# Borders between stages rebuilt in a two-block transformer kernel on one core

### What does this kernel compute?

```python
def rms_norm(x, w):
    xf = x.astype(jnp.float32)
    y = xf * lax.rsqrt(jnp.mean(xf * xf, axis=-1, keepdims=True) + EPS)
    return (y * w.astype(jnp.float32)).astype(x.dtype)
...
    for i in range(DEPTH):
        h = rms_norm(x, norm_mix_w[i])
        mem_n = rms_norm(mem, mem_norm_w[i])
        ...
        mo = memory_attention(qm.reshape(B, S, MEM_HEADS, HEAD_DIM), mem_n, mem_w_kv[i])
        x = x + jnp.concatenate([mix, mo], axis=-1) @ w_out[i]
        x = x + conv_glu(rms_norm(x, norm_ffn_w[i]), ffn_w_up[i], ffn_conv_w[i], ffn_conv_b[i], ffn_w_down[i])
    return rms_norm(x, final_norm_w)
...
def modulate(x, g, shift, scale):
    return rms_norm_2(x, g) * (1 + scale) + shift
...
def half_ffn(x, g, shift, scale, gate, w13, w2):
    return x + 0.5 * gate * swiglu(modulate(x, g, shift, scale), w13, w2)
```

### What was edited?

The ring gets four raw slots and three high parts, and a low part is written over its raw slot, so that a raw slot is loaded again only when its products are done. VectorE subtracts the first half of a low part and GpSimd the second. The modulation loads go from GpSimd's queue to SyncE's, between the weights. At a plain border the first two up slots are multiplied block by block, and the squares of the finished blocks are summed during the last down slot, whose blocks come in the order of `ORDER`. The norms MEM1, CTX0, FINAL, TOK0 and CTX1 are made step by step beside the up slots of the feed-forward before (`beside`), with their squares folded by GpSimd, and four norms get a second place for their parts (`XHB`, `XLB`, `XLC`). Feed-forwards use three banks for up products instead of four, and the first product of a sum opens its bank in place of a matmul with zeros.

```diff
-RAW = 3
-PAIRS = 2
-R = 6
+RAW = 4
+HIGHS = 3
+BANKS = 3
...
+SECOND = (MIX0, MEM1, CTX0, CTX1)
+BESIDE = (MEM1, CTX0, FINAL, TOK0, CTX1)
+AFTER = (FFN0, MIX1, FFN1, TOK1, TOK2, ODD0, ODD1, ODD2)
+ORDER = (0, 2, 4, 6, 1, 3, 5, 7)
...
-    high = sbuf("high", [PAIRS, TILES * P], F32R)
-    low = sbuf("low", [PAIRS, TILES * P], F32R)
+    low = nc.alloc_sbuf_tensor_at("low", [P, RAW, TILES * P], F32R, offset=nc.sbuf_base - RAW * TILES * P * 4)
+    high = sbuf("high", [HIGHS, TILES * P], F32R)
...
+        def modulation_loads(n):
+            if n not in MODULATION_LOADS:
+                return
+            f, first, last = MODULATION_LOADS[n]
+            if first == 0:
+                sy.wait_ge(x_added, added({0: "out0", 4: "out_a"}.get(f, "out1")))
+            for u in range(first, last):
+                q = MOD_FIRST[f] + u
+                if q >= MODS:
+                    sy.wait_ge(mod_used, q - MODS + 1)
+                sy.dma_start(MRING[:, q % MODS, :], src["wmod"][MODULATION[f][1] + u, :, :]
+                             ).then_inc(mod_arrived[q % MODS], 16)
...
-            sy.wait_ge(slots_split, n - RAW + 1)
+            sy.wait_ge(slots_used, n - RAW + 1)
             fill(n)
+            if n == RAW:
+                load("cst", cst[:, 2 * P:NCST], src["cst"][:, 2 * P:NCST])
+            if n == RAW + 2:
+                load("tab", tab[0:BUCKETS, :], src["tab"])
+                load("onehot", onehot[0:BUCKETS + 1, :], src["onehot"])
+            modulation_loads(n - RAW)
...
+        def split_back(end):
+            cols = slice(TILES * P // 2, TILES * P)
+            for n in range(next_slot[0], min(end, NSLOT)):
+                gp.wait_ge(halves_rounded, 2 * n + 1)
+                gp.tensor_tensor(low[:, n % RAW, cols], raw[:, n % RAW, cols], high[:, n % HIGHS, cols].bitcast(F32),
+                                 ALU.subtract).then_inc(back_split, 1)
+            next_slot[0] = end
+        def fold(norm, i):
+            done = (DK - 1) * BESIDE.index(norm) + i - 1
+            gp.wait_ge(squared, DK * norm + i + 1)
+            if done:
+                gp.wait_ge(squares_folded, done)
+            gp.tensor_tensor(SQ[:, ORDER[0], :], SQ[:, ORDER[0], :], SQ[:, ORDER[i], :], ALU.add
+                             ).then_inc(squares_folded, 1)
+        def fold_beside(norm, f):
+            for j in range(3, 10):
+                split_back(up_slot(f, j) + 4)
+                fold(norm, j - 2)
+        def fold_pairs(norm, f, first):
+            for j in range(first, first + 4):
+                split_back(up_slot(f, j) + 4)
+                for i in range(max(2 * (j - first), 1), 2 * (j - first) + 2):
+                    fold(norm, i)
...
+        def two_slots(n, banks, norm):
+            slot_ready(n + 1)
+            for k in range(DK):
+                xh, xl = x_parts(norm, k)
+                te.wait_ge(x_high, split_base(norm) + k + 1)
+                for s in range(2):
+                    hi, lo = tiles_of(n + s)
+                    for b in range(2):
+                        out = banks[s][:, b * S:(b + 1) * S]
+                        mm(out, hi[:, b * DK + k, :], xh, k == 0 and b == 0, False, skip_group_check=True)
+                        mm(out, lo[:, b * DK + k, :], xh, False, False, skip_group_check=True)
+                te.wait_ge(x_low, split_base(norm) + k + 1)
+                for s in range(2):
+                    hi, _ = tiles_of(n + s)
+                    for b in range(2):
+                        last = mm(banks[s][:, b * S:(b + 1) * S], hi[:, b * DK + k, :], xl, False, k == DK - 1,
+                                  skip_group_check=True)
+                    if k == DK - 1:
+                        last.then_inc(slots_used, 1)
...
+        def folded_sums(norm):
+            te.wait_ge(squares_folded, (DK - 1) * (BESIDE.index(norm) + 1))
+            add_square(norm, ORDER[0], True, True)
+        def pair_sums(norm, pair):
+            te.wait_ge(squares_paired, 3 * AFTER.index(norm) + pair + 1)
+            add_square(norm, ORDER[2 * pair + 1], pair == 0, False)
...
-        def last_down(n, source):
-            for m in range(DK):
+        def last_down(n, source, norm, name):
+            for at, m in enumerate(ORDER):
+                if m % 2:
+                    te.wait_ge(x_added, added(name, at - 3))
                 for kk in range(2):
                     last = mm3(acc_block(m), n, kk * DK + m, *source(kk), False, True, skip_group_check=True)
-                if m % 2 and m < DK - 1:
-                    last.then_inc(sums_paired, 1)
-            last.then_inc(slots_used, 1)
-        def out_projection(name, n, order):
-            open_sums()
+                last.then_inc(block_summed if at < DK - 1 else slots_used, 1)
+                if norm is not None and at in (5, 6):
+                    pair_sums(norm, at - 5)
+            if norm is not None:
+                pair_sums(norm, 2)
+                for k in (DK - 2, DK - 1):
+                    te.wait_ge(squared, DK * norm + k + 1)
+                    add_square(norm, ORDER[k], False, k == DK - 1)
...
+            def bank(j):
+                return WRK[:, j % BANKS, :]
             def up(j):
-                n = up_slot(f, j)
-                bank = WRK[:, j % 4, :]
-                if j >= 4:
-                    te.wait_ge(hid_low, FB * f + j - 3)
-                slot_products(n, bank, norm if j == 0 else None)
+                if j >= BANKS:
+                    te.wait_ge(hid_low, FB * f + j - BANKS + 1)
+                slot_products(up_slot(f, j), bank(j), norm, j == 0)
+                beside(j)
...
+            if norm in SECOND or norm == TOK0:
+                up(0)
+                up(1)
+            else:
+                two_slots(up_slot(f, 0), (bank(0), bank(1)), norm)
+                beside(0)
+                beside(1)
             te.wait_ge(*before_down)
-            open_sums()
-            if early is not None:
-                early()
...
-        def split_high(n, halves=(0, 1)):
+        def split_high(n):
             if n >= NSLOT:
                 return
             w = TILES * P // 2
-            for half in halves:
+            ac.wait_ge(arrived[n % RAW], 16 * (n // RAW + 1))
+            if n >= HIGHS:
+                ac.wait_ge(slots_used, n - HIGHS + 1)
+            for half in (1, 0):
                 cols = slice(half * w, (half + 1) * w)
-                if half == 0:
-                    ac.wait_ge(arrived[n % RAW], 16 * (n // RAW + 1))
-                    if n >= PAIRS:
-                        ac.wait_ge(slots_used, n - PAIRS + 1)
-                ac.activation(high[:, n % PAIRS, cols], raw[:, n % RAW, cols], ACT.Copy).then_inc(halves_rounded, 1)
-        def squares(source, before=()):
-            for k in range(DK):
-                if before:
-                    ac.wait_ge(*before[k])
-                ac.activation(SQ[:, k, :], source[:, k, :], ACT.Square).then_inc(squared, 1)
-        def root(norm, dst=RINV):
+                ac.activation(high[:, n % HIGHS, cols], raw[:, n % RAW, cols], ACT.Copy).then_inc(halves_rounded, 1)
...
+        def normed_input(norm, name):
+            for at, k in enumerate(ORDER):
+                square(X, k, x_added, added(name, at + 1))
+            root(norm)
+            for k in range(DK):
+                high_part(norm, k)
...
+        def beside_norm(norm, source, j, *before):
+            if 2 <= j < 10:
+                square(source, ORDER[j - 2], *before)
+            if j == 12:
+                root(norm)
+            if 12 <= j < 20:
+                high_part(norm, j - 12, SQ)
...
-        def split_low(n, halves=(0, 1)):
+        def split_low(n):
             if n >= NSLOT:
                 return
-            w = TILES * P // 2
-            for half in halves:
-                cols = slice(half * w, (half + 1) * w)
-                ve.wait_ge(halves_rounded, 2 * n + 1 + half)
-                last = ve.tensor_tensor(low[:, n % PAIRS, cols], raw[:, n % RAW, cols],
-                                        high[:, n % PAIRS, cols].bitcast(F32), ALU.subtract)
-            if 1 in halves:
-                last.then_inc(slots_split, 1)
-        def pairs(norm):
-            for p in range(4):
-                ve.wait_ge(squared, DK * norm + 2 * p + 2)
-                ve.tensor_tensor(SQ[:, 2 * p + 1, :], SQ[:, 2 * p, :], SQ[:, 2 * p + 1, :], ALU.add).then_inc(paired, 1)
-        def inverse(norm, dst=RINV):
+            cols = slice(0, TILES * P // 2)
+            ve.wait_ge(halves_rounded, 2 * n + 2)
+            ve.tensor_tensor(low[:, n % RAW, cols], raw[:, n % RAW, cols], high[:, n % HIGHS, cols].bitcast(F32),
+                             ALU.subtract).then_inc(front_split, 1)
...
+            if j == 12:
+                inverse(norm)
+            if 12 <= j < 20:
+                scale_block(j - 12, SQ, source, gain)
+            if 13 <= j < 21:
```

(217 more changed lines are left out.)

421 lines of the change are left out of this document (200 added, 221 removed).

### What did one profiled run look like?

One profiled execution on the slowest core, in us unless ns is written; L12 is line 12 of the kernel. 1 busy time (PEld: TensorE's weight loads), 2 busy tenths in 40 slices (PEclk: granted clock), 3 DMA queues, 4 the chain that ended last, 5 costly groups with the idle time before them and its releaser, 6 DMA issues.

```text
span 2471.3 us, 38698 instructions
## 1 busy us (share of the span) xinstructions
PE 2221.5 (90%) x16834; PEld 2117.2 (86%) x16846; DVE 1490.3 (60%) x2120; ACT 1024.4 (41%) x1566; POOL 114.4 (5%) x205
## 2 busy tenths in 40 slices
PE   7985987999896889998999999867999899988999
PEld 7974976899896678997999999836999799877999
DVE  6834643788744237887777777643666655534454
ACT  5540013544544235444444444424444444533443
POOL 0000000011000000110111011020000000000000
PEclk9986988999997789998999999969999899988999
DMA  6520002688553026884887787311566355432543
GB/s 248 187 103 0 1 1 72 233 308 304 179 178 118 1 80 233 310 301 176 284 311 258 264 299 289 124 47 52 212 241 247 144 182 187 151 122 70 187 179 129
DMA packets 73414, 433.03 MB, mean 175 GB/s; under 512 B 8339, under 2 KB 8483, under 8 KB 33052
## 3 DMA queue, kind: packets, MB, share of 16 engines
q1 hardware_dynamic: 45740, 329.85, 37.0%
q0 software_dynamic: 27216, 99.12, 11.6%
q10 hardware_dynamic: 288, 1.57, 0.2%
HBM read 429.45 MB, written 1.06 MB: 174 GB/s over the span
## 4 chain that ended last, share of the span: by engine, by line
PE 85%; DVE 10%; ACT 4%; issue 1%; DMA 0%; SPq 0%; ACTq 0%; DVEq 0%
PE WRK L365 57%; PE ACC L365 26%; DVE low L1392 1%; DVE AR L1408 1%; DVE RINV L1404 1%; ACT high L972 1%; DVE XL L1414 1%; ACT AR L1092 1%; DVE X L1461 1%; PE WRK L480 1%; DVE AR L1574 1%; DVE AR L1695 1%; DVE MRING L1470 1%; DVE tiny L1579 0%; ACT PROJ L1087 0%
## 5 line engine op out<-in xcount | busy, mean ns | idle before, releaser
L1392 DVE TENSOR_TENSOR low<-raw,high 128x1024 fp32r<-128x1024 f32 x618 | 729.5, 1221 | 553.8 <-ACT high L972 553.4
L365 PE MATMUL WRK<-XH,high 128*128 128x256 f32 x3320 | 957.2, 288 | 36.5 <-DVE XL L1414 35.0
L365 PE MATMUL WRK<-XL,high 128*128 128x256 f32 x3320 | 947.0, 285 | 0.0
L365 PE MATMUL WRK<-XH,low 128*128 128x256 f32 x3320 | 946.6, 285 | 0.0
L972 ACT ACTIVATE high<-raw 128x1024 fp32r<-128x1024 f32 x618 | 621.3, 1052 | 696.2 <-PE WRK L365 503.5
L365 PEld LDWEIGHTS WRK<-XH,high 128*128 128x128 f32 x3320 | 644.2, 194 | 47.0 <-issue 34.7
L365 PEld LDWEIGHTS WRK<-XL,high 128*128 128x128 f32 x3320 | 645.7, 194 | 0.3
L365 PEld LDWEIGHTS WRK<-XH,low 128*128 128x128 f32 x3320 | 645.1, 194 | 0.0
L365 PE MATMUL ACC<-HIDH,high 128*128 128x256 f32 x1232 | 351.3, 285 | 0.0
L365 PE MATMUL ACC<-HIDL,high 128*128 128x256 f32 x1232 | 349.9, 284 | 0.0
L365 PE MATMUL ACC<-HIDH,low 128*128 128x256 f32 x1232 | 349.8, 284 | 0.0
(11 more groups left out here) (298 smaller groups left out, 2007.4 us busy)
## 6 DMA issues: line engine op xcount, KB each, us to landing
raw<-in_weights SPq DMA_DIRECT2D x309, 1024.0 KB, 4.9
MRING<-in_wmod POOLq DMA_DIRECT2D x184, 512.0 KB, 4.9
cst<-in_cst SPq DMA_DIRECT2D x1, 1566.5 KB, 16.8
PROJ<-bias_line POOLq DMA_DIRECT2D x1, 1536.0 KB, 6.9
SIDE<-in_mem SPq DMA_DIRECT2D x1, 1024.0 KB, 4.9
X<-in_x SPq DMA_DIRECT2D x1, 1024.0 KB, 11.5
SIDE<-in_ctx ACTq DMA_DIRECT2D x1, 1024.0 KB, 4.9
y<-X SPq DMA_DIRECT2D x1, 1024.0 KB, 3.9
```

The costliest lines, as they stand in the source:

```text
L365: return te.matmul(out, lhsT, rhs, start=start, stop=stop, **kw)
L1392: last = ve.tensor_tensor(low[:, n % PAIRS, cols], raw[:, n % RAW, cols], high[:, n % PAIRS, cols].bitcast(F32), ALU.subtract)
```

### What were the times without the change?

| | |
|---|---|
| three runs | 2470.09, 2472.98, 2476.93 us; median 2472.98 us |
| the profiled execution | 2472.59 us, span 2471.3 us |
| busy share of TensorE, VectorE, ScalarE, GpSimd | 90%, 60%, 41%, 5% |
| TensorE's mean granted clock | 0.929 of full speed |
| moved by DMA | 433.03 MB, mean 175 GB/s |
| share of the chain that ended last | TensorE 85%, VectorE 10%, ScalarE 4% |

### What was expected?

The prediction took TensorE to set the time, with losses at the borders between feed-forwards. Side norms (62 us) and six plain borders (26 us) were to save 88 us together, giving 2385 us, between 2350 and 2425.

### Did it help?

The edit cost 4.7% of the run time.

The changed kernel takes 2590.2 us (median of four runs, 2586.27 to 2592.34) against 2472.64 us before (the three runs named above and one more): a ratio of 1.0474, 95% interval 1.0457 to 1.0491. It is 118 us slower. The profiled execution took 2591.94 us, its span is 2590.6 us, and TensorE's mean granted clock was 0.917.

The account below looks back on a forecast made before the run.

Parts of the forecast that it names:

- inside the feed-forwards I expect nothing: Inside feed-forwards: no change, as GpSimd's half takes about 2.34 us of a 5.76 us slot and VectorE sheds one subtraction.
- The strongest rival: GpSimd and VectorE slow each other, GpSimd needing 6.2 us a slot: 136 us more, 2521 us; slower in all 0.07.
- The weaker rival, late weights: Raw buffers freed only after their products, so weights come late beside modulation loads, eating part of the gain; no own chance.
- The gain at the borders: Between feed-forwards: 62 us from side norms and 26 us from plain borders, together 88 us.
- The four places of the side norms: MEM1, CTX0 with FINAL, TOK0, CTX1 leave the path: mean 16.6 us less about 1 us each, 62 us.
- the two that were measured before (22.9 and 10.3): Losses in us read before the change at CTX0 with FINAL and at TOK0; their mean, 16.6 us, sized all four places.
- The plain borders: Six borders without side norm: 2.9 us of low-part wait and perhaps 1.5 us of squares saved, 4.4 each, 26 us.

### Why was the prediction wrong?

**Main cause.** The kernel took 2590.2 us in place of 2472.64, and the 118 us come from giving GpSimd half of the subtraction that makes a low part. With that half put back on VectorE and all else as changed, the kernel took 2472.5 us, the time before (ratio 1.0001). Put alone into the kernel before, it made it 2550.92 us, 79 us slower. VectorE's subtraction, two inputs in SBUF, did not run while GpSimd's did: 288 of 309 began during GpSimd's 2.4 us, were held to its end and ended 1.08 us after it. The instruction's mean went from 1221 to 2486 ns, so VectorE spent 767 us on half the work, where the whole had cost 730. GpSimd's half was not late in itself: it was done 3.53 us (median) after ScalarE began to round the slot, where both halves had been done after 3.46 us before. VectorE's came at 4.61 us.

**The failing step: "inside the feed-forwards I expect nothing".** The prediction took GpSimd's time from a row where it worked alone, compared it with a slot's 5.76 us, and wrote that VectorE would be relieved of one of its two subtractions. GpSimd's part held (2.56 us against 2.34). VectorE was relieved of nothing, its one subtraction took 2.49 us in place of two of 1.22. The strongest rival did name the two engines slowing each other, but let it act through GpSimd's rate (6.2 us a slot), which never came near. It acted through VectorE, for the most part in the four feed-forwards with four modulation products in a round of three slots, whose rounds lost 108.1 us.

**A second condition, not seen.** The prediction asked whether each engine has time enough in a round, not what waits for what. The change also put the split of the next slot (its rounding and subtraction) behind the hidden block, which closed a circle of waits between ScalarE and VectorE: 20.15 us in ffn0 for a round of three slots, where TensorE needs 17.28. With the split moved ahead again and GpSimd keeping its half, 92 of the 118 us came back (2498.67 us); with GpSimd's half taken away as well, the kernel took 2443.83 us. So the half costs 55 us with the split ahead and 118 with it behind, and the order costs 29 us without the half and 92 with it. Both together cost 146 us against 2443.83, more than the 84 of the two alone.

**The weaker rival, late weights,** since a raw buffer is freed only after its products, was not the cause of the 118 us: with ring and loads as changed and only GpSimd's half put back, the loss was gone. But it was there: with the split ahead too, ScalarE's rounding waited 42.6 us in 24 places for weights, in the kernel before never. As the prediction had said of it, this may have eaten part of the gain; how much, no run shows.

**The gain at the borders was sized too large.** The mechanism was right for the side norms: they left the path, and the next feed-forward followed at once. With both halves on VectorE and the split ahead, the change is worth 28 us, not 88. The four places of the side norms gave 7.9, 19.7, 10.4 and 6.2 us, together 44, not 62, though these stretches were not cut clean of mixers and plain borders: the two that were measured before (22.9 and 10.3) gave nearly all they had, but their mean was carried to two others, where a norm of `X` follows (that this norm is what kept the rest is argued, not tried). The plain borders were to give 4.4 us each. The one before ffn1 gave 3.2 us in the changed kernel. With both halves on VectorE and the split ahead, the stretch from ffn3 to ffn4, which has one plain border and no side norm, gained 0.3 us, and the border behind ffn4 has its first product no sooner (20.0 us against 19.8), since a split between the adds holds up the last product by 3.2 us. The start up to ffn0 lost 10.7 us, and the rounds 10.6; what makes up the 10.7 was not tried.

### What carries over to other kernels?

Before half of an elementwise instruction goes from VectorE to GpSimd, look at its inputs: where both engines read two tensors from SBUF, they took turns in this kernel; the share saved VectorE nothing, and its next instructions waited too. Where two engines feed a third, write down the circle of waits that the order of the instructions closes and add up its pieces; here a busy share of 80% (VectorE's in ffn1) hid a circle of 20 us in a round of 17. A loss measured at two borders is no mean for the others: read each from the chain.

### What did the runs show of the hardware?

- VectorE's subtraction is not slowed in proportion to the overlap but held outright: it ended 1.08 us after GpSimd's (1.076 to 1.088 in all 288), whether it had begun 0.89 or 2.08 us into it. Alone it took 1.22 us.
- It depends on the inputs: VectorE's convolution taps with one input in PSUM took 0.48 us during GpSimd's subtraction and without it, while modulation products with both inputs in SBUF took 3.41 us in place of 1.21 when they began during it.
- It depends on GpSimd's reading: with GpSimd filling its half with zeros, seven modulation products that began 0.16 to 0.55 us into a fill of 0.95 us took their usual 1.21 to 1.23 us.
- It goes both ways: the 56 subtractions of GpSimd that began while a subtraction or a modulation product of VectorE ran took 2.7 to 3.4 us, the other 253 about 2.4 us. GpSimd's additions of 128x256, of which 29 in 35 began while VectorE's held subtraction ran, took 1.69 us in the mean; a product of that size in the same trace, with VectorE elsewhere, took 0.72 us.
